# Hybrid SSM and mixture-of-experts block, one core: scatters that add into the residual rows in DRAM replace plain scatters and a final combination

**Profile.** One profiled execution on the slowest core, in us unless ns is written; L12 is line 12 of the kernel. 1 busy time (PEld: TensorE's weight loads), 2 busy tenths in 40 slices (PEclk: granted clock), 3 DMA queues, 4 the chain that ended last, 5 costly groups with the idle time before them and its releaser, 6 DMA issues.

```text
span 1222.4 us, 23776 instructions
## 1 busy us (share of the span) xinstructions
PE 1028.7 (84%) x9589; PEld 599.5 (49%) x9590; DVE 435.7 (36%) x973; ACT 141.2 (12%) x264; POOL 264.6 (22%) x395
## 2 busy tenths in 40 slices
PE   2699999999999999999954998999999995647930
PEld 0475444445434444454542666666666763324620
DVE  6962324476361211232344222322222221101338
ACT  6302220001110000011120000000000000000003
POOL 1200040050000000000001343444444432213326
PEclk9899999999999999999966999999999998778975
DMA  8700035424430126811186899999999999999845
GB/s 336 269 1 1 1 92 155 129 61 128 129 91 29 43 57 278 314 69 69 69 324 274 336 370 423 423 422 378 422 424 423 422 421 425 425 427 424 355 184 239
DMA packets 81316, 301.42 MB, mean 247 GB/s; under 512 B 13921, under 2 KB 55137, under 8 KB 67181
## 3 DMA queue, kind: packets, MB, share of 16 engines
q1 hardware_dynamic: 71008, 273.42, 56.7%
q0 software_dynamic: 7680, 18.89, 4.0%
q10 hardware_dynamic: 2589, 8.57, 1.7%
HBM read 279.15 MB, written 23.20 MB: 247 GB/s over the span
## 4 chain that ended last, share of the span: by engine, by line
PE 76%; DMA 12%; DVE 5%; issue 3%; POOL 2%; ACT 1%; SPq 1%; POOLq 0%; DVEq 0%; ACTq 0%
PE ps L552 41%; PE ps L787 22%; PE ps L797 10%; DMA arena<-in_moe_w_up_dram 8%; DMA arena<-in_w_mod_dram 2%; DVE pad L1034 1%; SPq L284 1%; PE ps L754 1%; PE ps L637 1%; DMA sg<-u_rows,read_now 1%; PE ps L570 1%; DVE H L1034 1%; DMA arena<-y_rows 1%; POOL small L535 0%; DVE arena L1505 0%
## 5 line engine op out<-in xcount | busy, mean ns | idle before, releaser
L552 PE MATMUL ps<-arena 128*128 128x512 f32 (+3 forms) x1376 | 522.0, 539 | 4.3 <-DMA arena<-in_w_proj_ssm_dram 2.0
L552 PEld LDWEIGHTS ps<-arena 128*128 128x128 f32 x1376 | 252.4, 194 | 263.4 <-issue 254.0
L787 PE MATMUL ps<-arena,gate_bc 128*32 128x256 f32 x4480 | 268.4, 393 | 66.1 <-DMA arena<-in_moe_w_up_dram 38.0
L787 PEld LDWEIGHTS ps<-arena,gate_bc 128*32 128x32 f32 x4480 | 173.8, 113 | 151.4 <-issue 86.1
L1436 DVE STREAM_TRANSPOSE gate_bc<-sg 128x256 f32<-128x256 f32 x80 | 52.2, 653 | 309.0 <-PE ps L787 296.6
L797 PE MATMUL ps<-arena,gate_bc 128*32 128x256 f32 x2240 | 135.3, 379 | 0.0
L797 PEld LDWEIGHTS ps<-arena,gate_bc 128*32 128x32 f32 x2240 | 86.1, 110 | 34.8
L513 POOL DMA_INDIRECT y_rows<-sg,write_now x80 | 81.5, 1019 | 73.6 <-POOL write_now L510 70.0
L505 POOL DMA_INDIRECT sg<-u_rows,read_now x80 | 79.8, 998 | 63.1 <-POOL read_now L502 62.3
L1003 ACT ACTIVATE gate_bc<-ps 128x128 f32<-128x128 f32 x80 | 22.2, 277 | 487.0 <-PE ps L787 487.0
L482 POOL TENSOR_SCALAR small<-small 128x1 f32<-128x1 f32 x8 | 1.5, 190 | 338.6 <-ACT sg L973 338.6
(11 more groups left out here) (237 smaller groups left out, 594.6 us busy)
## 6 DMA issues: line engine op xcount, KB each, us to landing
arena<-in_moe_w_gate_dram SPq DMA_DIRECT2D x24, 2048.0 KB
arena<-in_moe_w_up_dram SPq DMA_DIRECT2D x24, 2048.0 KB
arena<-in_moe_w_down_dram SPq DMA_DIRECT2D x24, 2048.0 KB, 19.0
arena<-in_w_mod_dram SPq DMA_DIRECT2D x32, 512.0 KB, 3.5
H<-in_moe_w_gate_dram SPq DMA_DIRECT2D x8, 2048.0 KB
H<-in_moe_w_up_dram SPq DMA_DIRECT2D x8, 2048.0 KB
pad<-in_moe_w_down_dram SPq DMA_DIRECT2D x8, 2048.0 KB, 28.3
arena<-in_w_mod_dram SPq DMA_DIRECT2D x8, 1024.0 KB, 20.4
```

The costliest lines, as they stand in the source:

```text
L552: last = mm(out, lhsT, rhs, start=(i == 0), stop=(i == len(pairs) - 1))
L787: last = mm(ps[TS * c:TS * c + TS, 0, 0:2 * P], xT[:, k, :], e_gu[s][:, :, k, P * c:P * c + P], start=(k == 0), stop=(k == KD - 1))
```

**Old kernel.**

| | us |
|---|---|
| time, median of 3 runs | 1224.05 (1217.83 to 1225.82) |
| time of the profiled execution | 1224.26 |
| its span | 1222.4 |
| TensorE (PE) busy | 1028.7 (84%) |
| VectorE (DVE) busy | 435.7 (36%) |
| GpSimd (POOL) busy | 264.6 (22%) |
| ScalarE (ACT) busy | 141.2 (12%) |

**Reference program.**

```python
def hier_moe(u, w_coarse, b_coarse, w_fine, b_fine, w_gate, w_up, w_down):
    ...
    top_p, top_i = lax.top_k(p_fine, TOP_K_FINE)
    weights = p_grp * top_p / jnp.sum(top_p, axis=-1, keepdims=True)
    expert = grp * EXPERTS_PER_GROUP + top_i
    ...
    xs = xf[tok_sorted]
    h1 = lax.ragged_dot(xs, w_gate.astype(xs.dtype), group_sizes)
    h2 = lax.ragged_dot(xs, w_up.astype(xs.dtype), group_sizes)
    act = jax.nn.silu(h1) * h2
    ys = lax.ragged_dot(act, w_down.astype(act.dtype), group_sizes)
    ys = ys * w_sorted[:, None].astype(ys.dtype)
    out = jax.ops.segment_sum(ys, tok_sorted, num_segments=n_tok)

# in reference()
        y = hier_moe(u2, ...)
        h = h + gate2[:, None, :] * y
    return rms_norm(h, norm_f_g)
```

**Modification.** The scatter becomes an indirect DMA that adds its rows to `h_rows` in DRAM, whose rows are laid out by token. So the router weight of each slot has to be in the tile before it is scattered: a second set of one-hot matmuls (64, as many as those that make the slot table) puts the weights in slot order, and the multiplication by `gate2` takes the weight as its per-partition factor. Two scatters may name the same row of `h`, so each scatter waits until the one before it has landed. Empty slots, which the bounds check left out before, now add to spare rows behind the tokens. At the end only `h_rows` is read (4 MB in place of 12 MB), the 16 combinations are gone, and every output block is finished on VectorE. The first scatter also waits for `h` to be in DRAM.

```diff
--- before.py
+++ after.py
@@ -89,8 +89,7 @@
     with ctx:
         ps = ctx.enter_context(nc.psum_tensor("ps", [P, 8, HALF], F32))
         u2_rows = nc.dram_tensor("u2_rows", [SEQ + TS, D], F32, kind="Internal").ap()
-        h_rows = nc.dram_tensor("h_rows", [P, J * D], F32, kind="Internal").ap().rearrange("p (j d) -> p j d", j=J)
-        y_rows = nc.dram_tensor("y_rows", [2 * SEQ, D], F32, kind="Internal").ap()
+        h_rows = nc.dram_tensor("h_rows", [SEQ + TS, D], F32, kind="Internal").ap()
 
         H = sb("H", [P, J * D])
         arena = sb("arena", [P, ARENA])
@@ -106,7 +105,7 @@
         route = sb("route", [P, 188])
         tstart_i = sb("tstart_i", [P, NE + 3], I32)
         slot_read = sb("slot_read", [P, MAX_TILES], I32)
-        slot_write = vec[:, 0:MAX_TILES].bitcast(I32)
+        slot_weight = vec[:, 0:MAX_TILES]
         read_now = sb("read_now", [P, 2], I32)
         write_now = sb("write_now", [P, 2], I32)
 
@@ -158,8 +157,6 @@
         Ysp = H[:, 4096:6144].rearrange("p (j g h) -> p j g h", j=J, g=G)
 
         zeros = work[:, 3072:3328]
-        POOL_OUT = (0, 2)
-        OUT_ORDER = (1, 3, 0, 4, 2, 5, 6, 7)
         mod1_rep = sg[:, 0:HALF]
         gate1_bc, S2_bc, A2_bc = (work[:, 1024 * i:1024 * i + 1024] for i in range(3))
 
@@ -202,8 +199,7 @@
 
         hf = ar(0, 8192).rearrange("p (j d) -> p j d", j=J)
         gf_bc = ar(12288, D)
-        ycomb = [ar(12288 + D + 1024 * i, 1024) for i in range(2 * J)]
-        gf_tmp = ar(12288 + D + 2 * J * 1024, D)
+        gf_tmp = ar(12288 + D, D)
         gtmp, Y_flat = H[:, 6144:8192], H[:, 4096:6144]
 
         m_buf = [1, 2, 1, 2]
@@ -239,16 +235,16 @@
         valc = table(2 * J)
         rk, hi = (table(2 * J).rearrange("p (k j) -> p k j", k=2) for _ in range(2))
         oh_lo = table(2 * J * TS).rearrange("p (i s) -> p i s", s=TS)
+        oh_eq, oh_w = (sg[:, 512 * i:512 * i + 512].rearrange("p (i s) -> p i s", s=TS) for i in range(2))
         slot_f, slot_hi = table(MAX_TILES), table(MAX_TILES)
-        wsave = small[:, 56:72].rearrange("p (k j) -> p k j", k=2)
 
 
         x_v = a["x"].rearrange("b (c j) d -> (b c) j d", j=J)
         out_v = a["out"].rearrange("b (c j) d -> (b c) j d", j=J)
         u2_v = u2_rows[0:SEQ, :].rearrange("(c j) d -> c j d", j=J)
         u2_quarters = u2_rows.rearrange("t (q n) -> (t q) n", q=NC)
-        y_quarters = y_rows.rearrange("t (q n) -> (t q) n", q=NC)
-        y_v = [y_rows[SEQ * k:SEQ * k + SEQ, :].rearrange("(c j) d -> c j d", j=J) for k in range(2)]
+        h_quarters = h_rows.rearrange("t (q n) -> (t q) n", q=NC)
+        h_v = h_rows[0:SEQ, :].rearrange("(c j) d -> c j d", j=J)
         wmod_v = a["w_mod"].rearrange("l (p k) n -> p (l k) n", p=P)
         win_v = a["w_in"].rearrange("l (k p) n -> p (l k) n", p=P)
         wps_v = a["w_proj_ssm"].rearrange("l (k p) n -> p (l k) n", p=P)
@@ -381,6 +377,7 @@
             sp.wait_ge(sem("h_out"), 16 * J)
             load_gate_up(3, 3)
             sp.wait_ge(sem("routed"), 1)
+            sp.wait_ge(sem("weight_mm"), 1)
             load_down(3, 3)
 
             def next_expert(e, s):
@@ -397,9 +394,6 @@
             for e in range(NE // RING * RING, NE):
                 next_expert(e, e % RING)
 
-            last = sp.value_load(tstart_i[0:1, NE - 3:NE - 2], min_val=1, max_val=MAX_TILES)
-            sp.wait_ge(sem("tiles_done"), last)
-            load(hf, h_rows, "h_again")
             last = sp.value_load(tstart_i[0:1, NE - 2:NE - 1], min_val=1, max_val=MAX_TILES)
             sp.wait_ge(sem("tiles_done"), last)
             load(gf_bc, bcast(a["norm_f_g"], D), "gf_in")
@@ -408,11 +402,9 @@
                 sp.wait_ge(sem(f"y_rows_out{p}"), pairs * 16)
             stand(sp, "sp")
             for j in range(J):
-                for k in range(2):
-                    load(ycomb[2 * j + k], y_v[k][:, j, :], f"ycomb_in{j // 2}")
-            for j in OUT_ORDER:
-                pools = j in POOL_OUT
-                sp.wait_ge(sem("out_pool" if pools else "out_dve"), sum((i in POOL_OUT) == pools for i in range(j + 1)))
+                load(hf[:, j, :], h_v[:, j, :], f"hf_in{j}")
+            for j in range(J):
+                sp.wait_ge(sem("out_dve"), j + 1)
                 load(out_v[:, j, :], hf[:, j, :], "out_sent")
             sp.wait_ge(sem("out_sent"), 16 * J)
 
@@ -489,6 +481,7 @@
                              base=0, pattern=[[1, P]], channel_multiplier=-1).then_inc(sem("later_done"), 1)
             pool.wait_ge(sem("tiles_counted"), 1)
             inner = pool.value_load(tstart_i[0:1, NE + 2:NE + 3], min_val=NE // 2 - 2, max_val=MAX_TILES // 2 - 2)
+            pool.wait_ge(sem("weights_hot"), 1)
             pool.wait_ge(sem("routed"), 1)
             for s in range(2):
                 pool.wait_ge(sem(f"u2_out{s}"), 16 * (J // 2))
@@ -507,16 +500,23 @@
             def scatter(k, p, seen):
 
                 pool.wait_ge(sem("y_copied"), k + 2)
-                gp.tensor_copy(write_now[:, p:p + 1], slot_write[:, ds(k, 1)]).then_inc(sem(f"write_now{p}"), 1)
+                gp.tensor_copy(write_now[:, p:p + 1], slot_read[:, ds(k, 1)]).then_inc(sem(f"write_now{p}"), 1)
                 pool.wait_ge(sem(f"write_now{p}"), seen)
+                if not (isinstance(k, int) and k == 0):
+                    pool.wait_ge(sem(f"y_rows_out{1 - p}"), (seen + (p - 1)) * 16)
                 stand(pool, "pool")
-                gp.indirect_dma_start(y_quarters, bass.IndirectOffsetOnAxis(ap=write_now[:, p:p + 1], axis=0), y_tile[p], None, bounds_check=2 * SEQ * NC - 1, oob_is_err=False).then_inc(sem(f"y_rows_out{p}"), 16)
+                gp.indirect_dma_start(h_quarters, bass.IndirectOffsetOnAxis(ap=write_now[:, p:p + 1], axis=0), y_tile[p], None, compute_op=ALU.add).then_inc(sem(f"y_rows_out{p}"), 16)
 
             for p in range(2):
                 gather(p, p, 1, free=False)
             for p in range(2):
                 gather(2 + p, p, 2)
-            with pool.Fori(1, inner + 1) as m:
+            pool.wait_ge(sem("h_out"), 16 * J)
+            pool.wait_ge(sem("u2_pad"), 32)
+            for p in range(2):
+                gather(4 + p, p, 3)
+                scatter(p, p, 1)
+            with pool.Fori(2, inner + 1) as m:
                 for p in range(2):
                     gather(m * 2 + (2 + p), p, m + 2)
                     scatter(m * 2 + (p - 2), p, m)
@@ -525,11 +525,6 @@
             for p in range(2):
                 scatter(inner * 2 + (2 + p), p, inner + 2)
 
-            def gain(q):
-
-                pool.wait_ge(sem("scaled"), POOL_OUT.index(q) + 1)
-                gp.tensor_tensor(hf[:, q, :], hf[:, q, :], gf_bc, ALU.mult).then_inc(sem("out_pool"), 1)
-
             def inverse_rms(j):
                 pool.wait_ge(sem("ssq3_done"), j + 1)
                 step(gp.tensor_scalar(rstd[:, j:j + 1], ssq[:, j:j + 1], EPS, None, ALU.add))
@@ -538,8 +533,6 @@
             pool.wait_ge(sem("gf_in"), 16)
             for j in range(J):
                 inverse_rms(j)
-                if j - 1 in POOL_OUT:
-                    gain(j - 1)
 
 
         @block.tensor
@@ -776,6 +769,11 @@
                 for q in range(NC):
                     last = mm(ps[TS * q:TS * q + TS, 0, 0:MAX_TILES], oh_lo[:, i, :], oh_hi[:, i, :], start=(i == 0), stop=(i == 2 * J - 1))
             last.then_inc(sem("slot_mm"), 1)
+            pe.wait_ge(sem("weights_hot"), 1)
+            for i in range(2 * J):
+                for q in range(NC):
+                    last = mm(ps[TS * q:TS * q + TS, 1, 0:MAX_TILES], oh_w[:, i, :], oh_hi[:, i, :], start=(i == 0), stop=(i == 2 * J - 1))
+            last.then_inc(sem("weight_mm"), 1)
             pe.wait_ge(sem("routed"), 1)
 
             def gate_up(g, s):
@@ -936,8 +934,9 @@
 
 
             act.wait_ge(sem("zeros_ready"), 1)
-            act.dma_start(u2_rows[SEQ:SEQ + TS, :].rearrange("(p r) (c n) -> p (r c) n", p=TS, n=256),
-                          zeros[0:TS].unsqueeze(1).to_broadcast([TS, D // 256, 256])).then_inc(sem("u2_pad"), 16)
+            for rows in (u2_rows, h_rows):
+                act.dma_start(rows[SEQ:SEQ + TS, :].rearrange("(p r) (c n) -> p (r c) n", p=TS, n=256),
+                              zeros[0:TS].unsqueeze(1).to_broadcast([TS, D // 256, 256])).then_inc(sem("u2_pad"), 16)
 
             with act.Fori(0, 2) as n:
                 gate_pair(n, 0)
@@ -973,7 +972,7 @@
                 fn(sg[:, :], h[:, j, :], ACT.Square, accum_out=ssq[:, j:j + 1]).then_inc(sem("ssq2_done"), 1)
 
             def rows_out(j):
-                act.dma_start(h_rows[:, j, :], h[:, j, :]).then_inc(sem("h_out"), 16)
+                act.dma_start(h_v[:, j, :], h[:, j, :]).then_inc(sem("h_out"), 16)
                 act.wait_ge(sem("u2_done"), j + 1)
                 act.dma_start(u2_v[:, j, :], u2t[j % 2]).then_inc(sem(f"u2_out{j % 2}"), 16)
                 act.wait_ge(sem("u2t_mm"), j + 1)
@@ -1010,13 +1009,10 @@
 
 
             for j in range(J):
```

(38 more changed lines are left out.)

**Predicted.** TensorE and the DMA engines were taken to bound the expert stage together, with chained scatters' landing time now setting the tile. 1224 + 75 (longer tiles) - 17 (shorter end) = 1282 us; predicted 1280 us, range 1203 to 1390 us.

**After the run.** The kernel now needs 11.5% more time.

The changed kernel takes 1362.33 us (median of 4 runs, 1356.06 to 1366.95), the kernel before 1222.03 us. The ratio is 1.1145 (95% interval 1.1105 to 1.1186): 140 us slower.

A forecast was written before the change was run, and what follows sets the result against it.

The forecast's parts named there:

- the direction: Whole kernel: slower by over 1% at 0.64, within 1% at 0.12, faster by over 1% at 0.24.
- the chain of scatters: Expert stage: each scatter is issued only when the one before has landed, so a tile takes at least one landing time.
- the main term: Expert stage: 80 tiles at 7.2 us in place of 6.2 us, 576 us, some 75 us more.
- 7.2 us for a tile: Expert stage: an adding scatter estimated to land in 6 to 9 us with the weights streaming, likely about 7.2.
- Its other row: Near the end of the expert stage: a plain scatter took 10.6 us to land (1139.71 to 1150.28).
- The term that had no number: Expert stage: extra reads and written empty slots, with the DMA share already near 1, also slow it; no size given.
- two in flight hid the landing: Expert stage before the change: two scatters in flight hid a landing time longer beside the weight stream than alone.
- the stream thins out when tiles wait: Expert stage: the weight stream eases when tiles wait, the reason for choosing about 7.2 us from 6 to 9 us.
- The final stage: End of kernel: from issue of the loads 25 to 28 us in place of 45, so 17 to 20 us less.
- The second set of one-hot matmuls: Before the first tile: about 5 us, falling into the 7 us of the first gather, so costing nothing.

**Why the prediction was wrong.**

The prediction had the direction, and the chain of scatters as the mechanism. It mis-sized the main term, the time of a tile, and gave the adding itself no price. It gave 1280 us with a range to 1390; the kernel took 1362 us.

**The main cause, measured.** Each adding scatter has to wait until the one before has landed, and beside the weight stream an adding scatter takes about 11.0 us to land, so that the next is issued 11.7 us after it. In the changed kernel 35 of the 79 intervals between scatters were of 10 us or more, together 419 us. The expert stage, measured from the first scatter to the last, grew from 494 to 654 us. Chained and adding scatters put into the kernel before, into rows filled with zeros and with its old final stage, gave 652 us. Of these 157 us more, chaining plain scatters gave 60 us by itself, adding without the chain 76 us, and 21 us came only from both together. With the weight stream cut to a sixteenth from the fifth expert on, the changed kernel took 438 us from first to last scatter and the kernel before 435 us, and GpSimd's waits on the scatter before fell from 332.2 to 13.7 us. So it is chain times landing time beside the stream, and not the chain, the issue or the one-hot matmuls in themselves. TensorE's granted clock over the stage was lower too, 0.87 in place of 0.94, but it is not what paced the long intervals: at their end GpSimd was waiting for the landing.

**The step that failed: 7.2 us for a tile.** The prediction took 6 to 9 us for an adding scatter beside the stream, "likely about 7.2", and so 75 us more. Measured were intervals of 11.7 us beside the stream, 4.7 us without it, and 8.27 us on average, which is 159 us more. The average lies within the 6 to 9 us only because the many short intervals without the stream make up for the long ones. The 7.2 us fits the plain scatter: with plain scatters chained, and nothing else changed, an interval beside the stream was 7.5 to 8 us, the mean of all was 7.0 us, and the kernel took 1281 us. The prediction read 7.0 us for a gather (658.97 to 665.93), in a stretch whose DMA share was only 0.79 from 659 to 666 us; chained plain scatters landed after 6.9 us (median of 48 waits), so the price was fair for a plain transfer that is waited for. (Its other row, 10.6 us for a plain scatter, had two in flight.) The error was to price the adding at hardly anything on top: it adds about 4 us to the landing beside the stream (11.0 us, median of 49 waits, against 6.9 us). Without the stream an adding scatter landed after 4.0 us (issued at 888.97, landed at 892.94), and the chain cost hardly anything, because GpSimd's own round of a gather and a scatter took longer: 4.7 us with adding scatters, 4.2 us with plain ones, and the difference is their longer issue (1.60 against 1.02 us).

**The term that had no number.** The prediction said that the extra reads fall into a stage with a full DMA share and "work the same way", and put nothing into the sum. With adding scatters alone, each slot with a row of its own and two in flight as before, the kernel took 1302 us, 82 more than before; from first to last scatter it was 76 us. This is more than the chain by itself (60 us). The bytes that the profile counts don't show why: the queue of gathers and scatters has 18.90 MB in that run and 18.89 MB before, and the HBM reads are 279.15 MB in both, so the 8 MB of rows that are read to be added to are not in the count and can't be ruled out as a part of the cost. The packets of the queue doubled, from 7680 to 15360. If the gathers kept their 48 each, a scatter went from 48 packets to 144, 9 for each of the 16 engines in place of 3.

With four result and four gather buffers in place of two and two, not chained, a tile still took about 7.5 us beside the stream, and a scatter landed after 28 us in place of 13 us (medians of the waits that show it). So with two or four in flight the queue had the same rate beside the stream, about 7.5 us for a gather and an adding scatter. That run took 1268 us, and its stage 535 us, 41 more than before. The DMA engines were busy for 0.96 of the stage before and of this one, which is 475 us of 495 and 514 us of 535: 39 us more for the same counted bytes, nearly as much as the stage grew. At 420 GB/s the 8 MB of uncounted reads would be an estimated 20 us of it. So about half of the 76 us matches the time that adding scatters take from engines that were already full, and the rest went away with the deeper buffers. The prediction had named the full engines and left out this price.

The Trainium skill, "DMA: Bandwidth & Descriptors", section "Queues, rings and completion order", says that each DMA engine goes round between the queues that have work, one whole packet at a time. By that rule three times the packets give three times the turns lost to the weight stream. The runs agree with it in direction (three times the packets, about 4 us more to land beside the stream; without it the chain added 3 us over the whole stage), but none changed the number of packets alone, so the rule as the cause is argued and not shown.

**What held.** Before, two in flight hid the landing: with plain scatters most intervals were 5.1 to 5.3 us from 700 to 800 us, with the DMA share at 0.98. Two adding scatters in flight do not suffice: 7.1 to 7.8 us. That the stream thins out when tiles wait held as well: from 700 to 800 us the DMA engines moved 327 GB/s in place of 406. The final stage gave back about what was estimated: from the issue of the loads to the end 24.7 us in place of 45, with 25 to 28 us forecast; from the last scatter on, 19 us less, with 17 forecast. The second set of one-hot matmuls (the router weights put in slot order) cost nothing: they ran from 657.2 to 660.4 us, and the first tile was transposed at 665.43 us, before the change at 665.93 us.

**Could the wait be left out?** Two tiles can hold the two results of one token, so two scatters can name one row. The Trainium skill, "DMA: Bandwidth & Descriptors", section "Rules for kernel authors", says that an accumulating DMA reads its destination and writes it later, that another write landing in between is lost, and that one waits for the earlier DMA's semaphore. No run here took the wait away from scatters that share rows; the runs without it had a row for each slot.

**What to carry to other kernels.**

A transfer that is taken off the critical path by having two in flight comes back onto it when it has to be waited for, and its price is then the landing time beside whatever else the DMA engines do, not alone: here 11.0 us against 4.0 us. Price an adding scatter apart from a plain one (a landing of 11.0 against 6.9 us beside a full stream), and ask what a whole queue gets through, since the gathers in the same queue are held up as well. Before giving up a combination at the end (19 us here), multiply the new wait by the number of tiles (80). Where the DMA engines are full, count what a transfer takes of their time too, and not its bytes alone: 39 us here, which more buffers did not give back.

**What the runs showed of the hardware.**

- An adding scatter of 128 rows of 1 KB takes GpSimd 1.60 us to issue, a plain one 1.02 us.
- The same 80 + 80 gathers and scatters are 7680 packets when the scatters are plain and 15360 when they add, for the same 18.9 MB. The reads of the rows that are added to are in no count of the profile: it has 279.15 MB read from HBM with plain scatters and with adding ones.
- Beside a weight stream with the DMA share at 1.0, the queue of gathers and scatters got through a gather and a plain scatter in 5.2 us or less, a gather and an adding scatter in 7.5 us with two or four in flight, and in 11.7 us when each scatter waited for the one before. With four adding scatters in flight in place of two each landed after 28 us in place of 13 us.
- An adding scatter landed 11.0 us after its issue beside the full stream (955.52 to 966.57) and 4.0 us after it with the DMA share at 0.32 (888.97 to 892.94); a chained plain one 6.6 us after it beside the full stream (806.35 to 812.97).
- For the same counted bytes the 80 adding scatters kept the 16 DMA engines busy for 39 us more of the expert stage (475 us before, 514 us with four buffers of each kind).
- Engine time that the waits left free did not go to the weights: from 700 to 800 us the changed kernel moved 327 GB/s where the kernel before moved 406, since a slot of the ring is loaded again only when the tiles of its expert are done, and these were late.
